# Expert weight loads of a two-layer mixture-of-experts kernel, divided between two issuing engines

### What does this kernel compute?

```python
def expert_block(args):
    xb, e = args                       # rows of expert e, its weights wg, wu, wd of 1024 x 1024 f32
    return (jax.nn.silu(xb @ wg[e]) * (xb @ wu[e])) @ wd[e]
```

### What was edited?

ScalarE issues, on a queue of its own, every second unit from the twelfth of each layer's numbering on (units 11, 13, ... 95, 97, ... 105 and 108, 110, ... 186), 88 in all. For expert e these are the three units that take the slots of its units 0, 2 and 4. ScalarE does so at the end of its work for expert e: after the sigmoid and the gathered rows' activations, each issue behind a wait until the unit in the slot has been used. SyncE leaves these units out and issues the others in order.

```diff
+OTHER_QUEUE = tuple(v for layer in range(DEPTH)
+                    for v in range(LAYER_BASE[layer] + RING, LAYER_BASE[layer] + RING + NE * EU, 2)
+                    if v not in (POOL_UNIT, POOL_UNIT + 1 + NE * EU) and v < LAYER_BASE[1] + (NE - 1) * EU)
...
+        def unit_copy(layer, e, n):
+
+            s, _ = ring_slot(first_unit(layer, e) + n)
+            src = (moe_wg, moe_wu, moe_wd)[n // 2][layer, e, (n % 2) * HALF:(n % 2 + 1) * HALF, :]
+            return slot(s).rearrange("p (k n) -> p k n", k=4), src.rearrange("(p k) n -> p k n", p=P)
...
             def load_expert(layer, e):
                 for n in range(AHEAD if layer == e == 0 else 0, EU):
-                    load_unit(layer, e, n)
+                    if first_unit(layer, e) + n not in OTHER_QUEUE:
+                        load_unit(layer, e, n)
...
                 nc.scalar.activation(sig, bank(4), ACT.Sigmoid).then_inc(sem("sig_ready"), 1)
                 if e // 2 + 1 < PAIRS:
                     gathered(layer, 2 * (e // 2 + 1) + e % 2, 6, e % 2)
+                for n in (0, 2, 4):
+                    to = v + n + RING
+                    if to in OTHER_QUEUE:
+                        l2 = int(to > POOL_UNIT)
+                        e2, n2 = divmod(to - LAYER_BASE[l2], EU)
+                        used(act, v + n)
+                        dst, src = unit_copy(l2, e2, n2)
+                        load(dst, src, f"ring_loaded_{ring_slot(to)[0]}")
```

More of the change, by code:

```diff
@@ L500, in load_unit @@
                 s, _ = ring_slot(v)
-                src = (moe_wg, moe_wu, moe_wd)[n // 2][layer, e, (n % 2) * HALF:(n % 2 + 1) * HALF, :]
-                to, of = slot(s).rearrange("p (k n) -> p k n", k=4), src.rearrange("(p k) n -> p k n", p=P)
+                to, of = unit_copy(layer, e, n)
                 if v in LAST_UNITS:
```

### Where does the old version spend its time?

One profiled execution on the slowest core, in us unless ns is written; L12 is line 12 of the kernel. 1 busy time (PEld: TensorE's weight loads), 2 busy tenths in 40 slices (PEclk: granted clock), 3 DMA queues, 4 the chain that ended last, 5 costly groups with the idle time before them and its releaser, 6 DMA issues.

```text
span 1200.6 us, 12399 instructions
## 1 busy us (share of the span) xinstructions
PE 1133.3 (94%) x5282; PEld 493.3 (41%) x5282; DVE 362.8 (30%) x733; ACT 166.8 (14%) x397; POOL 8.0 (1%) x10
## 2 busy tenths in 40 slices
PE   8997998899999999999998889999999999988986
PEld 3543554545444333343333227543333433333322
DVE  1569899663111111111111115212111111111113
ACT  1201233514100000001000005200000100000000
POOL 0000000000000000000000010000000000000000
PEclk9998999899999999999999999999999999999999
DMA  9999897983999999999999999999999999999994
GB/s 387 407 376 379 289 361 269 400 321 158 431 429 430 433 429 430 430 431 430 431 430 430 431 424 430 424 429 432 431 429 432 430 430 433 430 430 430 431 430 182
DMA packets 41017, 480.17 MB, mean 400 GB/s; under 512 B 5120, under 2 KB 6400, under 8 KB 9472
## 3 DMA queue, kind: packets, MB, share of 16 engines
q1 hardware_dynamic: 39904, 476.91, 94.7%
q10 hardware_dynamic: 1056, 2.43, 0.7%
HBM read 476.18 MB, written 1.05 MB: 397 GB/s over the span
## 4 chain that ended last, share of the span: by engine, by line
PE 74%; DMA 18%; DVE 6%; ACT 1%; issue 1%; another core or an unknown queue 0%; SPq 0%; DVEq 0%
PE ps L910 44%; DMA ring<-in_moe_wu 16%; PE ps L902 5%; PE ps L918 4%; PE ps L664 3%; DMA ring<-in_mod_w 2%; PE ps L759 2%; PE ps L667 2%; DVE ring L1342 1%; PE ps L722 1%; PE ps L607 1%; PE ps L670 1%; PE ps L740 1%; DVE modp L1342 1%; PE ps L928 1%; PE ps L582 1%
## 5 line engine op out<-in xcount | busy, mean ns | idle before, releaser
L910 PE MATMUL ps<-ring,tra 128*64 128x512 f32 x2048 | 453.9, 597 | 24.2 <-DMA ring<-in_moe_wu 19.3
L910 PEld LDWEIGHTS ps<-ring,tra 128*64 128x64 f32 x2048 | 147.6, 138 | 322.3 <-issue 281.1
L910 PE MATMUL ps<-ring,work 128*64 128x512 f32 x1024 | 226.8, 595 | 1.9 <-DVE work L1693 1.9
L910 PEld LDWEIGHTS ps<-ring,work 128*64 128x64 f32 x1024 | 71.6, 137 | 135.6 <-issue 133.3
L1237 ACT ACTIVATE work<-ps 128x512 f32<-128x512 f32 x32 | 19.1, 597 | 506.5 <-PE ps L910 506.5
L1691 DVE TENSOR_TENSOR work<-work,ps 128x512 f32<-128x512 f32 x32 | 22.0, 687 | 205.7 <-PE ps L910 205.7
L1230 ACT ACTIVATE tra<-ps,cols 128x128 f32<-128x128 f32 x128 | 48.1, 456 | 255.3 <-PE ps L902 255.3
L1688 DVE TENSOR_TENSOR work<-ps,work 128x512 f32<-128x512 f32 x32 | 22.1, 691 | 202.1 <-ACT work L1237 202.1
L902 PEld LDWEIGHTS ps<-extra,xn 128*128 128x128 f32 x512 | 61.0, 195 | 24.3 <-issue 22.7
L902 PE MATMUL ps<-extra,xn 128*128 128x128 f32 x512 | 66.9, 285 | 1.4 <-DVE extra L1601 1.4
L918 PE MATMUL ps<-work,extra 64*128 64x512 f32 x256 | 63.6, 615 | 1.6 <-DVE work L1697 1.6
(11 more groups left out here) (192 smaller groups left out, 729.2 us busy)
## 6 DMA issues: line engine op xcount, KB each, us to landing
ring<-in_moe_wg SPq DMA_DIRECT2D x64, 2048.0 KB, 29.6
ring<-in_moe_wu SPq DMA_DIRECT2D x63, 2048.0 KB, 29.7
ring<-in_moe_wd SPq DMA_DIRECT2D x63, 2048.0 KB, 30.0
ring<-in_mod_w SPq DMA_DIRECT2D x40, 1024.0 KB, 9.6
ring<-in_mod_w SPq DMA_DIRECT2D x4, 2048.0 KB, 17.1
ring<-in_attn_wqkv SPq DMA_DIRECT2D x4, 2048.0 KB, 11.4
ring<-in_attn_wo SPq DMA_DIRECT2D x2, 2048.0 KB, 11.2
ring<-in_tokens SPq DMA_DIRECT2D x4, 512.0 KB, 18.0
```

The lines of the kernel that those rows point to most:

```text
L910: last = mm(ps[SLOTS * h:SLOTS * h + SLOTS, b, :], lhs(k0 + k), w[:, k, h * NB:(h + 1) * NB], start=(k0 + k == 0), stop=(k0 + k == KT - 1) ...
```

### What were the times without the change?

| | |
|---|---|
| time, median of 3 runs | 1201.13 us (1200.76 to 1202.65) |
| the profiled execution | 1202.47 us, span 1200.6 us |
| TensorE busy | 1133.3 us, 94% |
| VectorE / ScalarE busy | 362.8 us / 166.8 us |
| moved by DMA | 480.17 MB, mean 400 GB/s |
| DMA from 300 to 1170 us, by slices of 30 us | 420 to 433 GB/s |
| chain that ended last | PE 74%, DMA 18%, DVE 6% |

### What did the forecast say?

The prediction took the DMA transfers, not TensorE, to bound the kernel where the change acts. Losses of 5.4, 5 and 2 us were summed to 12 us, giving 1212 us, range 1201 to 1221.

### Did it help?

Run time went up by 2.8%.

With the change the kernel takes 1235.8 us (1235.26 to 1236.13), against 1201.42 us before: 1.0285 times as long, with a 95% interval of 1.0267 to 1.0302. The forecast was 1212 us, 1201 to 1221: the direction is right, the size a third of what happened. The profiled execution spans 1234.3 us, before 1200.6 us.

The account below looks back on a forecast made before the run.

Parts of the forecast that it names:

- The transfers bound the kernel, and a second queue adds no bytes: Where the change acts, transfers and not TensorE set the time, at 430 GB/s; the change moves the same bytes.
- The rival of the prediction: Over some 870 us of stream, two queues draw say 440 GB/s: 20 us back, about 1193 us; chance of faster 0.15.
- Late first refills in layer 0: At layer 0's first expert, the stream starts 3.4 us later, then has a 2.0 us hole: 5.4 us lost.
- Late first refills in layer 1: At layer 1's start, the first refill at 763.25 us falls away, the second stands at 766.68: an estimated 5 us lost.
- both losses reach the end: Both layers end on the weight stream, so the 5.4 and 5 us count in full in the kernel's time.
- The order of the last units: At layer 0's end, the last unit shares the engines with later SyncE units; TensorE leaves perhaps 2 us later.
- What else uses SyncE's queue: Beyond each layer's first expert, later issues are hidden while the queue is ten units deep; no term for other loads.

### Why was the prediction right in its direction and wrong in its size?

The prediction was 1212 us (1201 to 1221), as a sum of late first refills of the ring in both layers (5.4 and 5 us) and of late last units in layer 0 (2 us); measured were 1235.8 us. The main cause of the difference: with two filled queues the DMA engines took equal numbers of packets from both, so a 1 MB transfer of 1 KB packets on SyncE's queue (the pooling weights between the layers) got 7% of the bytes (from 712 to 735 us) while ScalarE's queue moved mostly the next layer's weights, in 16 KB packets. The pooling weights landed at 742.4 instead of 712.9 us, TensorE waited 15.87 us for them and the band behind them, the experts of layer 1 began 24 us later, and the weight stream, with its ring full, lost 22.9 us there. With the pooling weights read in 8 KB runs, everything else as in the change, they landed at 713.7 us, the stream lost 8.9 us there and the loss of the kernel fell from 2.85% to 1.55% of its time (1235.8 to 1221.04 us): 14.8 of the 34.4 us. The same layout with a single queue changed nothing (ratio 0.9996). Giving the first refills back to SyncE, alone, brought 7.4 us. What is left, some 12 us if the parts add up, goes to the late landing of each layer's last units: with these left to SyncE as well, TensorE left layer 0 only 0.5 us later than before instead of 5.7.

Point by point:

- **The transfers bound the kernel, and a second queue adds no bytes.** Right. In the middle of layer 1 two queues moved 25.85 MB in 60 us, one queue 25.72 MB. The rival of the prediction, more than 430 GB/s from two queues, fell with that. The Trainium skill, "DMA: Bandwidth & Descriptors", section "Issuing engines are not separate DMA queues", says that transfers run on the same 16 engines whichever engine starts them; these traces agree (431 GB/s with two queues in that stretch, 429 with one).
- **Late first refills in layer 0, 5.4 us.** Right for the stream, mechanism and size: it lost 5.4 us there (314 against 392 GB/s over 30 us), and with SyncE issuing the first refills again it ran at 393 GB/s. At the end of the layer TensorE gained 4.2 us of that (721.79 against 726.00 us).
- **Late first refills in layer 1, about 5 us, and both losses reach the end.** Right mechanism, over-sized. Leaving both layers' first refills to SyncE gave 7.4 us back, not 10.4. In layer 1 the first load then went out 3.7 us after the experts' first matmul, not 7.1 us. The stream ended 8.8 us earlier (1200.4 against 1209.2 us), of which the 5.4 us of layer 0 leave 3.4 us for layer 1. And not all of it reached the end, as layer 1 then ended on TensorE: from the end of the stream to the end of the kernel it took 26.8 us, with the change 25.1 us.
- **The order of the last units, about 2 us and in layer 0 only.** Under-sized. With the first refills on SyncE, so that layer 0's stream lost next to nothing, TensorE still left layer 0 5.7 us later than before; with the last units on SyncE as well it was 0.5 us. And at the end of layer 1 it took 25.1 us from the end of the stream to the end of the kernel, not 19.9: 5.2 us that the sum didn't have. The units of the two queues land out of order (unit 185 at 1174.7 us, unit 184 at 1180.7 us), and TensorE takes them in order. Of the 5.2 us, 1.7 are TensorE's clock: behind its wait of 2.50 us for unit 184 it was granted 0.68 of full speed, and 16 matmuls took 5.35 us instead of 3.65.
- **What else uses SyncE's queue.** This is the step that failed. The prediction counted only 2 MB units and took every later issue to be hidden while the queue is ten units deep, so it put the loads that share SyncE's queue at nothing. They cost 14.8 us. The pooling unit was in the diff's own list of exceptions, and before the change the pooling weights landed at 712.9 us and the band at 714.3, only 5.5 and 4.0 us ahead of the mixer's first matmuls at 718.35: loads with almost no slack. The Trainium skill, "DMA: Bandwidth & Descriptors", section "Queues, rings and completion order", states that each engine goes round between the queues that have work, at the granularity of packets. This trace agrees, as far as counts can: 632 of the profile's packets from either queue between 712 and 735 us, with 9.18 MB from one and 0.65 MB from the other. With that rule the 1 KB runs in the pooling load's access pattern would have been the thing to cost.

The terms of the sum make 12.4 us, which with the 1201.1 us before is 1213.5 and not 1212; that changes nothing here.

With ScalarE's share kept to 66 units in the middle of the layers the kernel took 1206.01 us (ratio 1.0035), and the pooling weights, still in 1 KB packets, landed at 712.9 us as before. So the second queue is nearly free where both queues are deep and carry equal packets; the loss is in the first refills, the pooling weights and the last units. The 3.6 us between the spans of that run and of the kernel before (1204.2 and 1200.6 us) are not the stream's, which ended at the same time (1180.9 and 1180.7 us). TensorE waited there until 1125.19 us for the last unit of ScalarE's queue, which landed 8.6 us behind a later one of SyncE's, and for no weights after that; 1.6 us of the 3.6 are the slower clock behind that wait (16 matmuls in 5.25 instead of 3.65 us). That the rest is the order of landing was read from the trace, and not tried by a run of its own.

### What carries over to other kernels?

Before a second DMA queue is filled, list everything that the first one carries, with its run length and its slack: here a load in runs of 1 KB, harmless alone, was starved beside runs of 16 KB (63.1 us to landing, 36.2 in runs of 8 KB), and this one late load between two stages held up the stream behind it (22.9 us lost there, 8.9 with the 8 KB runs). With the engines saturated (430 GB/s here), the second issuer brought no bandwidth; it only changed when loads were issued and in which order they landed, and both mattered at the first and the last units of a stage.

### What did the hardware show that was not expected?

Packets of 1 KB are only a little slower in themselves. The 632 of SyncE's queue between 712 and 735 us used 7.9% of the 16 engines' time, 29.1 us in all: 46 ns each, 22 GB/s on one engine. ScalarE's queue, mostly packets of 16 KB, moved 9.18 MB in 93.3% of it, 27 GB/s on one engine. What starved the 0.65 MB was sharing turns: with one queue, a stretch in which 795 of 999 packets were under 2 KB moved 428 GB/s, and beside the second queue all 16 engines together moved 428 GB/s too. So the rate of the whole doesn't show the starvation; the packets and bytes by queue do, and the load's own time to landing.
